# Read-out inputs for the latent tokens alone, and state products that nobody reads left out

## What was changed

The first two HGRN query tiles and the last two of the four tiles of values and gates are projected for the latent tokens alone. So are three of the nine RWKV tiles: the two of the read-out vector r and that of the gate; their shift and sigmoid are cut likewise. In the delta rule the first chunk has no products with the zero state, and the last chunk no update of the state. In the RWKV products the first chunk of a direction skips its map's factor on the zero state, and the last chunk its whole map. In the RWKV scores, context chunks form no factors and no scores for r.

```diff
@@ -296,8 +296,10 @@
     return Tile(outs + [(0, 0, S, part_of(CTX, S), True, to[:, -S:].unsqueeze(1), S)])
 
 
-def token_tile(to):
-
+def token_tile(to, ctx=True):
+
+    if not ctx:
+        return Tile([(0, t * P, P, part_of(CTX + t * P, P), False, to[:, CT:NCH], P) for t in range(TT)])
     return Tile([(t // 4, t % 4 * P, P, part_of(t * P, P), False, to[:, 0:4] if t < 4 else to[:, 4:NCH], P) for t in range(NCH)])
 
 
@@ -1873,45 +1875,49 @@
     def tensor(eng, sem):
         for c in range(TT):
             yield c / TT
-            eng.wait_ge(sem["state"], c + 1)
-            for m in range(4):
-                ins = nc.tensor.matmul(K.psum[:, banks[0], m * P:(m + 1) * P], kb_e[:, m, c * P:(c + 1) * P], state[:, m], start=True, stop=True)
-            ins.then_inc(sem["ks"], 1)
             if c >= 1:
+                eng.wait_ge(sem["state"], c)
+                for m in range(4):
+                    ins = nc.tensor.matmul(K.psum[:, banks[0], m * P:(m + 1) * P], kb_e[:, m, c * P:(c + 1) * P], state[:, m], start=True, stop=True)
+                ins.then_inc(sem["ks"], 1)
                 eng.wait_ge(sem["ocopied"], c)
-            for m in range(4):
-                nc.tensor.matmul(K.psum[:, banks[2], m * P:(m + 1) * P], q_e[:, m, c * P:(c + 1) * P], state[:, m], start=(m == 0), stop=False, skip_group_check=True)
-            yield (c + 0.3) / TT
-            eng.wait_ge(sem["z"], c + 1)
+                for m in range(4):
+                    nc.tensor.matmul(K.psum[:, banks[2], m * P:(m + 1) * P], q_e[:, m, c * P:(c + 1) * P], state[:, m], start=(m == 0), stop=False, skip_group_check=True)
+                yield (c + 0.3) / TT
+                eng.wait_ge(sem["z"], c)
+            z = v_beta[:, 0] if c == 0 else zz
             for hh in range(8):
-                ins = nc.tensor.matmul(K.psum[:, banks[1], hh * HD:(hh + 1) * HD], xt[:, 2 * c + hh % 2, hh // 2], zz[:, hh * HD:(hh + 1) * HD], start=True, stop=True)
+                ins = nc.tensor.matmul(K.psum[:, banks[1], hh * HD:(hh + 1) * HD], xt[:, 2 * c + hh % 2, hh // 2], z[:, hh * HD:(hh + 1) * HD], start=True, stop=True)
             ins.then_inc(sem["vn"], 1)
             yield (c + 0.6) / TT
             eng.wait_ge(sem["vcopied"], c + 1)
-            for m in range(4):
-                ins = nc.tensor.matmul(K.psum[:, banks[3], m * P:(m + 1) * P], k_decay[:, c, m * P:(m + 1) * P], vn[:, m * P:(m + 1) * P], start=True, stop=True)
-            ins.then_inc(sem["kv"], 1)
+            if c < TT - 1:
+                for m in range(4):
+                    ins = nc.tensor.matmul(K.psum[:, banks[3], m * P:(m + 1) * P], k_decay[:, c, m * P:(m + 1) * P], vn[:, m * P:(m + 1) * P], start=True, stop=True)
+                ins.then_inc(sem["kv"], 1)
             for m in range(4):
                 for hh in (2 * m, 2 * m + 1):
                     ins = nc.tensor.matmul(K.psum[:, banks[2], hh * HD:(hh + 1) * HD], attn[:, 2 * c + hh % 2, hh // 2], vn[:, hh * HD:(hh + 1) * HD],
-                                           start=False, stop=(hh % 2 == 1), skip_group_check=True)
+                                           start=(c == 0 and hh == 0), stop=(hh % 2 == 1), skip_group_check=True)
             ins.then_inc(sem["out"], 1)
 
     def vector(eng, sem):
         link = Chain(eng, sem["v"])
-        yield 0.0
-        nc.vector.memset(state[:], 0.0).then_inc(sem["state"], 1)
-        for c in range(TT):
-            yield (c + 0.2) / TT
-            eng.wait_ge(sem["ks"], c + 1)
-            nc.vector.tensor_tensor(zz[:], v_beta[:, c], K.psum[:, banks[0]], ALU.subtract).then_inc(sem["z"], 1)
+        for c in range(TT - 1):
             yield (c + 0.75) / TT
             eng.wait_ge(sem["kv"], c + 1)
-            link(nc.vector.tensor_tensor(upd[:], K.psum[:, banks[3]].rearrange("p (m n) -> p m n", m=4), over_rows(K.head_ones, 4), ALU.mult))
-            for m in range(4):
-                ins = nc.vector.scalar_tensor_tensor(state[:, m], state[:, m], row_e[:, m, c * P + P - 1:c * P + P], upd[:, m], ALU.mult, ALU.add)
+            updated = K.psum[:, banks[3]].rearrange("p (m n) -> p m n", m=4)
+            if c == 0:
+                ins = nc.vector.tensor_tensor(state[:], updated, over_rows(K.head_ones, 4), ALU.mult)
+            else:
+                link(nc.vector.tensor_tensor(upd[:], updated, over_rows(K.head_ones, 4), ALU.mult))
+                for m in range(4):
+                    ins = nc.vector.scalar_tensor_tensor(state[:, m], state[:, m], row_e[:, m, c * P + P - 1:c * P + P], upd[:, m], ALU.mult, ALU.add)
             ins.then_inc(sem["state"], 1)
-            eng.wait_ge(sem["state"], c + 2)
+            eng.wait_ge(sem["state"], c + 1)
+            yield (c + 1.2) / TT
+            eng.wait_ge(sem["ks"], c + 1)
+            nc.vector.tensor_tensor(zz[:], v_beta[:, c + 1], K.psum[:, banks[0]], ALU.subtract).then_inc(sem["z"], 1)
 
     def scalar(eng, sem):
         for c in range(TT):
@@ -2385,8 +2391,8 @@
     whole = lambda x: x[:].rearrange("p n t -> p (n t)")
     kv, states = (whole(x).rearrange("p (j n x) -> p j n x", j=NCH, n=4) for x in (k, c))
     o, square = (whole(e)[:, i * 1024:(i + 1) * 1024].rearrange("p (t x) -> p t x", t=TT) for i in range(2))
-    tiles = ([feature_tile(f[:, n]) for n in range(4)] + [feature_tile(q[:, m]) for m in range(2)]
-             + [token_tile(ig[:, :, t * P:(t + 1) * P]) for t in range(4)] + others)
+    tiles = ([feature_tile(f[:, n]) for n in range(4)] + [feature_tile(q[:, m], ctx=False) for m in range(2)]
+             + [token_tile(ig[:, :, t * P:(t + 1) * P], ctx=t < 2) for t in range(4)] + others)
     near, far = range(4), range(4, 8)
     chain = in_turn(
         (46, hgrn_logs(nc, K, f, e, k, c, e_tot)),
@@ -2483,7 +2489,14 @@
 
     nt, ws = 9, K.stream
     first = ws.take(nt)
-    segs = [(0, CTX, 1), (CTX, S, CTX + 2)]
+    context, latent = (0, CTX, 1), (CTX, S, CTX + 2)
+
+    def segs(t):
+
+        return [latent] if t in (0, 1, 8) else [context, latent]
+
+    def place(t, at):
+        return banks[(t % 2) * 2 + (at > 0)]
 
     def gpsimd(eng, sem):
         yield 0.0
@@ -2495,11 +2508,11 @@
             eng.wait_ge(ws.landed[(first + t) % ws.N], 16 * ((first + t) // ws.N + 1))
             if t >= 2:
                 eng.wait_ge(sem["emptied"], t - 1)
-            for g, (at, n, col) in enumerate(segs):
+            for at, n, col in segs(t):
                 for k in range(KD):
                     if k % 2 == 0:
                         yield (t + (at + n * k / KD) / T2) / nt
-                    m = nc.tensor.matmul(K.psum[:, banks[(t % 2) * 2 + g], :n], ws.weights(first + t, k), h2[:, k, at:at + n], start=(k == 0), stop=(k == KD - 1))
+                    m = nc.tensor.matmul(K.psum[:, place(t, at), :n], ws.weights(first + t, k), h2[:, k, at:at + n], start=(k == 0), stop=(k == KD - 1))
             m.then_inc(ws.used, 1)
 
     def scalar(eng, sem):
@@ -2509,8 +2522,8 @@
             eng.wait_ge(ws.used, first + t + 1)
             if t >= 2:
                 eng.wait_ge(sem["shifted"], t - 1)
-            for g, (at, n, col) in enumerate(segs):
-                m = nc.scalar.activation(px[:, t % 2, col:col + n], K.psum[:, banks[(t % 2) * 2 + g], :n], ACT.Copy)
+            for at, n, col in segs(t):
+                m = nc.scalar.activation(px[:, t % 2, col:col + n], K.psum[:, place(t, at), :n], ACT.Copy)
             m.then_inc(sem["emptied"], 1)
 
     def vector(eng, sem):
@@ -2518,13 +2531,13 @@
         for t in range(nt):
             yield (t + 1.25) / nt
             eng.wait_ge(sem["emptied"], t + 1)
-            for at, n, col in segs:
+            for at, n, col in segs(t):
                 m = nc.vector.tensor_tensor(p_mix[:, t, at:at + n], px[:, t % 2, col - 1:col - 1 + n], px[:, t % 2, col + 1:col + 1 + n], ALU.add)
             link(m)
-            for at, n, col in segs:
+            for at, n, col in segs(t):
                 m = nc.vector.scalar_tensor_tensor(p_mix[:, t, at:at + n], p_mix[:, t, at:at + n], 0.5, px[:, t % 2, col:col + n], ALU.mult, ALU.subtract)
             link(m)
-            for at, n, col in segs:
+            for at, n, col in segs(t):
                 m = nc.vector.scalar_tensor_tensor(p_mix[:, t, at:at + n], p_mix[:, t, at:at + n], K.mu[:, t:t + 1], px[:, t % 2, col:col + n], ALU.mult, ALU.add)
             m.then_inc(sem["shifted"], 1)
 
@@ -2538,7 +2551,7 @@
         yield 0.0
         eng.preload_act_table_set(SIGMOID)
         nc.scalar.activation(p_mix[:, 6], p_mix[:, 6], ACT.Tanh)
-        nc.scalar.activation(p_mix[:, 8], p_mix[:, 8], ACT.Sigmoid)
+        nc.scalar.activation(p_mix[:, 8, CTX:], p_mix[:, 8, CTX:], ACT.Sigmoid)
         eng.preload_act_table_set(LOG_EXP)
 
     def vector(eng, sem):
@@ -2825,7 +2838,11 @@
 
 def rwkv_products(nc, K, d, kke, koT, bt, cd, xt, v_T, re, e_tot, y, kz, wu, moves):
 
-    LAT = range(CT, NCH)
+    first, last = ORDER[d][0], ORDER[d][-1]
+
+    def moved_before(j):
```

(55 more changed lines are left out.)

## What the kernel has to compute

```python
state0 = jnp.zeros(...)                     # gated delta rule, block one
def step(state, inp):
    q_e, at, u_c, w_c, k_d, dec = inp
    v_new = u_c - jnp.einsum('bhck,bhkv->bhcv', w_c, state)
    o = jnp.einsum('bhck,bhkv->bhcv', q_e, state) + jnp.einsum('bhij,bhjv->bhiv', at, v_new)
    state = state * dec[..., None, None] + jnp.einsum('bhck,bhcv->bhkv', k_d, v_new)
    return state, o
...
def hgrn2_mixer(p_ctx, p_lat, ...):         # block two
    qc, ffc, fbc, ic, gc = jnp.split(p_ctx, 5, axis=-1)
    ql, ffl, fbl, il, gl = jnp.split(p_lat, 5, axis=-1)
    ...                                     # scan context, then latent, both ways
    return readout(ol_f + flip(ol_b), gl), readout(oc_f + flip(oc_b), gc)
...
def rwkv7_scan(r, w, k, v, kk, ak, s0):
    def step(s, inp):
        r_t, w_t, k_t, v_t, kk_t, ak_t = inp
        sa = jnp.einsum('bhvk,bhk->bhv', s, kk_t)
        s = s * w_t[:, :, None, :] - sa[..., None] * ak_t[:, :, None, :] + v_t[..., None] * k_t[:, :, None, :]
        return s, jnp.einsum('bhvk,bhk->bhv', s, r_t)
...
    p = p + (centred_shift(p) - p) * mu     # rwkv7_mixer: both segments, then
    r, k, v, wdf, wdb, adf, adb, gd = jnp.split(p, ...)
    g = jax.nn.sigmoid(gd) @ g_up
...
    a_lat, a_ctx = hgrn2_mixer(...)         # second_block, last layer: a_ctx,
    b_lat, b_ctx = rwkv7_mixer(...)         # b_ctx are not used
    xl = xl + g1l * (jnp.concatenate([a_lat, b_lat, c_lat], axis=-1) @ w_out[layer])
    xl = xl + g2l * hierarchical_moe(h2l, ...)
```

## Baseline

| | |
|---|---|
| median of 3 runs | 2250.73 us (2246.52 to 2254.26) |
| the profiled execution's own time | 2251.25 us |
| its span in the trace | 2249.4 us |
| TensorE busy | 2050.2 us (91%), 12162 matmuls |
| VectorE busy | 932.7 us (41%) |
| ScalarE busy | 485.2 us (22%) |
| GpSimd busy | 103.9 us (5%) |
| mean granted TensorE clock | 0.952 |

### Profiler output for the unedited kernel

How to read it: one execution, slowest core, us unless ns; L and a number is a source line. 1 busy time by engine, 2 the same in 40 slices (tenths; PEclk the granted TensorE clock), 3 DMA queues, 4 the chain that set the end, 5 groups by cost and what they waited for, 6 DMA issues and landing times. The chain is left out here.

```text
span 2249.4 us, 29281 instructions
## 1 busy us (share of the span) xinstructions
PE 2050.2 (91%) x12162; PEld 1218.3 (54%) x12162; DVE 932.7 (41%) x1954; ACT 485.2 (22%) x984; POOL 103.9 (5%) x126
## 2 busy tenths in 40 slices
PE   8999999989699999998999998798777999999994
PEld 3445565536466334585695554584664555544452
DVE  6671074324643113248424677848744221111112
ACT  1000162142122102243123164325122100000001
POOL 0000000002310000000000000201200000000001
PEclk9999999999899999999999998898888999999997
DMA  4222201110010863111112010000026899999995
GB/s 160 75 75 79 80 11 38 58 52 27 19 37 33 340 249 122 51 52 38 38 57 116 19 39 22 8 2 29 2 94 285 368 425 425 423 425 423 424 426 226
DMA packets 54516, 330.33 MB, mean 147 GB/s; under 512 B 6512, under 2 KB 11248, under 8 KB 36080
## 3 DMA queue, kind: packets, MB, share of 16 engines
q1 hardware_dynamic: 53232, 324.26, 36.4%
q0 software_dynamic: 1152, 4.19, 0.5%
HBM read 311.65 MB, written 14.68 MB: 145 GB/s over the span
## 5 line engine op out<-in xcount | busy, mean ns | idle before, releaser
L3444 PE MATMUL psum<-m_ring,m_xg 128*64 128x512 f32 x1024 | 229.6, 604 | 15.4 <-issue 14.3
L246 PE MATMUL psum<-h,wring 128*128 128x512 f32 (+1 forms) x448 | 170.5, 530 | 8.2 <-PEq L93 4.8
L550 PE MATMUL psum<-x,wring 128*128 128x512 f32 x384 | 167.1, 598 | 7.2 <-DMA wring<-in_w1f 7.2
L3444 PEld LDWEIGHTS psum<-m_ring,m_xg 128*64 128x64 f32 x1024 | 78.1, 139 | 163.6 <-issue 162.3
L550 PEld LDWEIGHTS psum<-x,wring 128*128 128x128 f32 x384 | 73.6, 192 | 99.7 <-issue 91.5
L3429 PEld LDWEIGHTS psum<-m_sel,m_htok 128*128 128x128 f32 x1024 | 119.5, 196 | 13.7 <-issue 12.2
L3429 PE MATMUL psum<-m_sel,m_htok 128*128 128x128 f32 x1024 | 123.8, 280 | 1.4 <-DVE m_sel L3420 1.4
L246 PEld LDWEIGHTS psum<-h,wring 128*128 128x128 f32 x448 | 83.5, 192 | 75.3 <-issue 64.4
L3454 DVE TENSOR_TENSOR m_hid<-rstd,psum 64x512 f32<-64x512 f32 x32 | 22.1, 691 | 230.1 <-ACT rstd L3450 230.1
L3469 PE MATMUL psum<-m_ring,m_hid_t 128*64 128x512 f32 x512 | 113.4, 595 | 0.7 <-ACT m_hid_t L3572 0.7
L2502 PE MATMUL psum<-h,wring 128*128 128x256 f32 (+1 forms) x288 | 96.5, 486 | 1.3 <-PEq L93 1.2
(11 more groups left out here) (605 smaller groups left out, 3152.5 us busy)
## 6 DMA issues: line engine op xcount, KB each, us to landing
m_ring<-in_w_gate SPq DMA_DIRECT2D x32, 2048.0 KB, 25.4
m_ring<-in_w_up SPq DMA_DIRECT2D x32, 2048.0 KB, 27.4
m_ring<-in_w_down SPq DMA_DIRECT2D x64, 1024.0 KB, 25.5
wring<-in_w1f SPq DMA_DIRECT2D x60, 512.0 KB, 3.2
ada_ring<-in_w_ada SPq DMA_DIRECT2D x12, 2048.0 KB, 10.6
wring<-in_w2f SPq DMA_DIRECT2D x31, 512.0 KB, 3.2
expert_rows<-tmp SPq DMA_DIRECT2D x16, 512.0 KB, 26.8
wring<-in_w1v SPq DMA_DIRECT2D x12, 512.0 KB, 3.2
```

The costliest lines, as they stand in the source:

```text
L246: return nc.tensor.matmul(place(t, out), lhs, rhs, start=(k == 0), stop=(k == KD - 1))
L550: m = nc.tensor.matmul(K.psum[:, banks[t % 4]], ws.weights(first + t, k), h[:, k], start=(k == 0), stop=(k == KD - 1))
L3444: m = nc.tensor.matmul(K.psum[i * SLOTS:(i + 1) * SLOTS, UP + s], W.xg[:, k, s], w[:, k], start=(k == 0), stop=(k == KD - 1))
```

## Timing with the edit

Change in run time: -0.78%.

The changed kernel takes 2234.69 us, the median of 5 runs (2230.59 to 2238.83), where the kernel before takes 2250.73 us in 5 runs beside it (2242.84 to 2259.2): 16 us less. The ratio is 0.9922, with a 95% interval of 0.9904 to 0.9941, which is 13 to 22 us. The profiled execution took 2230.59 us, with a span of 2228.7 us and a mean granted clock of 0.947.

The account below looks back on a forecast made before the run. TensorE was taken to bound both projection stretches, dependent steps to count in the delta rule, and chains in the RWKV directions. Savings of 7.3 + 5.5 + 3 + 6 = 21.8 us, less 2 us for waits, gave 2231 us, between 2222 and 2241.

Parts of the forecast that it names:

- the first term: HGRN-stage and RWKV projections: TensorE-bound, so products left out save 7.3 us and 5.5 us.
- the price of a product: Projections: 36.9/160 = 0.231 us per 256-column product, 87.3/768 = 0.114 us per 128-column one.
- the forecast's 12.8: Projections: 7.3 us from HGRN query and gate tiles, 5.5 us from three RWKV tiles.
- 12 products forecast at 1.4 us: Delta rule: the products left out, 12 in all, claimed to be worth 1.4 us.
- Each product left out should come back whole: Two projection stretches: TensorE busy 312.18 of 321.00 and 109.42 of 115.00 us, so cuts return in full, 7.3 and 5.5 us.
- 2 us for waits: Whole kernel: 2 us deducted from the summed saving for waits that come up in TensorE's place.
- the clock as the way to end slower: Projection stretches: granted clock falls from 0.99 and 1.00 to 0.94, adding 24.4 us, 2253 us; slower given 0.02.
- 3 us forecast: Gated delta rule: TensorE idles 33 of 242 us, so dependent steps count; 3 us saved, half hidden by woven-in projections.
- Part of the gain is thus paid back: Delta rule: the 3 us saving was put as half hidden by the projections woven in.
- 6 us forecast: Two RWKV directions: cuts in scores and products save about 3 us each, 6 in all, some free off the chain.
- the path that was named: RWKV directions: chains, with TensorE busy 125.97 of 151.00 us in one; about 3 us saved in each.
- the masking: RWKV products: masking of one chunk left out, 0.692 us with its two additions, beside eight matmuls.

## Review

### Why the prediction was right in sum, and which steps failed

The forecast was 2231 us, between 2222 and 2241, and faster; 2234.69 us were measured. That the sum came so close is in good part luck: two errors of the first term, the price of a product and what of it comes back, went opposite ways. The main cause of the gain is less work in three places, by the stages' lengths in the traces before and after: the delta rule's shortened scan (321.0 to 317.5 us), the projections of latent tokens alone (HGRN stage 328.4 to 322.2 us, RWKV projections 115.2 to 112.3 us) and the two RWKV directions (300.8 to 291.1 us together; about 6 us where the granted clock was alike). With the projections' cuts alone the kernel ran 6.5 us (2.9 to 10.1) faster than before, with the directions' cuts alone 7.9 us (4.1 to 11.5). With the delta rule's 3.5 us, read from the traces, that makes 18 us, in line with the whole change's 13 to 22.

- **The price of a product: too low by half.** The prediction divided a group's busy time by its count and took 0.231 us for a product of 256 columns and 0.114 us for one of 128. The count is of rows, and every float32 product has two: 32 rows of 256 columns vanished for 16 products. TensorE's busy time fell by 13.0 us in the HGRN stage and 8.4 us in the RWKV projections. When the waits described next were taken away and no product changed, the two fell by 15.0 and 10.4 us against the kernel before, 25.4 together and so twice the forecast's 12.8. In the delta rule, 12 products forecast at 1.4 us likewise took 2.7 us of TensorE. Two products of 512 columns take 1.88 us at the full granted clock, 0.94 us each. The Trainium skill, in "FP8 and Floating Point Precision", section "TensorE Precision Notes", puts a true float32 product at four passes through the array. At 2.4 GHz, 0.94 us for 512 columns are 4.4 cycles a column, which agrees roughly, if a pass takes a cycle a column; no run here shows a single pass.

- **"Each product left out should come back whole": it did not.** TensorE was busy 97% and 95% of the two stretches, and the prediction read that as the bound of all their work. Of the 25.4 us of products, 6.2 + 2.9 = 9.1 us came back as shorter stages. TensorE's idle time in the two stages grew by 12.3 us, and by subtraction the products that were left took 4.0 us longer, behind the waits (next point). Against these, the forecast had taken off 2 us for waits. The engines' order is fixed when the program is built, and most of the cut tiles stood just ahead of places where TensorE takes up a chain of other engines. In the RWKV projections the norms are ready 26.6 us after the stage's start, behind the loads and the tables; TensorE came to them after 19 us in place of 26, and waited 7.5 us. In the HGRN stage its wait ahead of the transposes grew from 2.2 to 9.1 us. With an empty part put into the order ahead of both places, and no work changed, the HGRN stage took 314.1 and the RWKV projections 105.8 us, and the kernel 2213.06 us. So the waits were the cause: with such gaps in both kernels the cuts bring 10.2 and 11.0 us, 21.2 of the 25.4. The two errors of the prediction, half the price and the full return, nearly cancelled by luck: 12.8 us forecast for 9.1.

- **After the wait the clock is lower for a while.** The prediction took off 2 us for waits in TensorE's place, and named the clock as the way to end slower. The granted clock of the two stretches fell from 0.99 and 1.00 to 0.97 in both, not to 0.94. The cost shows right behind the wait. In the timeline after the change, two products of 512 columns (four rows) behind the wait take 3.17 us, and the next two 1.88:

```profile
1014.11 1.12 PE L2178 MATMUL psum<-const,h_e 128*128 128x128 f32 x4 [9.07 <-DVEq L128]
1015.02 3.17 PE L246 MATMUL psum<-h,wring 128*128 128x512 f32 x4
...
1019.33 1.88 PE L246 MATMUL psum<-h,wring 128*128 128x512 f32 x4
```

  The granted clock of the same places was 0.50, the lower of its two levels (1.2 GHz), and then 1.00 (2.4 GHz); the clock is the third number from the end:

```profile
1014.00:1016.00 2.00, 1.89 (x6) 1.38 (x7) 0.69 (x2) 0.00 (x0) 0.00 (x0) 0.50 0.00 0
1018.00:1020.00 2.00, 2.00 (x15) 1.69 (x14) 1.34 (x3) 0.60 (x1) 0.00 (x0) 1.00 0.40 125
```

  Behind the wait of 2.2 us before the change, the same two products took 1.88 us, at a granted clock of 1.00:

```profile
1025.00 0.66 PE L2172 MATMUL psum<-const,h_e 128*128 128x128 f32 x4 [2.20 <-DVEq L128]
1025.49 1.88 PE L246 MATMUL psum<-h,wring 128*128 128x512 f32 x4
```

  The Trainium skill says in "TensorE: Matmul & The Clock Gate", section "HAM oscillation — how this bites in real kernels", that a wait between groups of products can send the array back to its half clock, so that the next group starts cold. The trace agrees at this place, with 3.17 in place of 1.88 us.

- **The delta rule: 3 us forecast, 3.5 found.** Before the first chunk's value products, a fill, eight products and a subtraction were left out. This cut was not run alone, but the stage took 320.4 to 322.9 us in four traces with the old scan and 317.5 us in both with the new one. TensorE's timeline before, around that place:

```profile
669.52 0.68 PE L1462 MATMUL psum<-g_pool 64*64 64x64 f32 x8 [0.18 <-ACT g_pool L1511]
671.56 1.13 PE L1878 MATMUL psum<-g_pool,g_kbe 128*128 128x128 f32 x8 [1.36 <-DVE g_pool L1903]
672.52 1.06 PE L1883 MATMUL psum<-g_pool,g_qe 128*128 128x128 f32 x8
673.42 1.88 PE L1085 MATMUL psum<-h,wring 128*128 128x512 f32 x4
675.13 1.89 PE L1887 MATMUL psum<-g_pool 128*128 128x64 f32 x16
```

  and after:

```profile
669.19 0.68 PE L1464 MATMUL psum<-g_pool 64*64 64x64 f32 x8 [0.18 <-ACT g_pool L1513]
670.42 2.00 PE L1890 MATMUL psum<-g_vbeta,g_pool 128*128 128x64 f32 x16 [0.55 <-DVEq L128]
```

  From the start of the inverse's last group to that of the value products it was 5.6 us, and is 1.2 us; the products of the merge that stood in between are done later. Part of the gain is thus paid back, as the prediction had it.

- **The directions: 6 us forecast, about 6 found, but half of it not on the path that was named.** The prediction called the directions chains that TensorE doesn't bound, as it was busy 125.97 of 151 us. At like granted clock the part with the scores, up to the first product of the inverse, got shorter by 1.6 us in the first direction and 1.5 in the second. There TensorE was busy only 46.64 of 63.35 us. The part with the products, up to the scan, got shorter by 1.8 and 1.4 us. But here TensorE was busy 33.57 of 34.90 us before the change, and VectorE, which does the masking, 9.58 us. With the old code this part of the first direction took 34.9, 33.4 and 31.8 us at granted clocks of 0.90, 0.95 and 1.00, so it goes with TensorE's clock. The saving fits the eight products that went (an estimate: 16 rows at 0.114 us are 1.8 us), which the forecast had named beside the masking. The mean over the whole direction hid that TensorE bounds one part of it. The trace after the change alone, with 10.6 us won in the first direction and 0.9 us lost in the second, would mislead, as the first had the full clock at its start and the three others about half.

### What to carry to other kernels

An engine that is busy 95% of a stage doesn't bound each piece of it, and one that is busy 83% can bound a part of it. Where its order is fixed, work taken out ahead of a join, the place where it takes up a chain of other engines, turns into a wait there, until the join is moved later too. After such a cut, look at the waits first, and move what can be done meanwhile ahead of the join; here two lines that only moved work gave back 14.6 us in the two stages, nearly as much as the whole change had brought. And count by known products how many rows one of them makes before a group's time is divided by its count.

### What was not expected

- A float32 product leaves two rows in the trace: counts fell by 32 and 64 for 16 and 32 products.
- TensorE idled 9.07 us, and the next two products of 512 columns took 3.17 in place of 1.88 us.
- Each RWKV direction began at about half the granted clock or at the full one, in six traces of one execution each. With the old code its first 12 us had 0.51, 0.59 and 0.58 in the first direction and 0.60, 0.59 and 1.00 in the second; with the new code 1.00, 0.58 and 1.00, and 0.54, 1.00 and 1.00. What turns it was not tried, nor whether the change has a part in it. With the new code the second direction took 67.2 us up to the first product of the inverse when it began at about the half clock, and 64.4 and 64.3 us when it began at the full one.
